# Sixteen of the 22 gate and value tiles of a gated feed-forward layer as seven block products (Strassen, Winograd's form) instead of eight

## The edit

Tiles 0 to 5 of each layer are made as before. For each of tiles 6 to 21 the gate and the value tile together are seen as a product of 2 x 2 blocks: weights A11, A12 (gate, first and second half of the 1024 inputs), A21, A22 (value), and activations B11, B12, B21, B22 (input half, token half), already multiplied by gain and rstd. Seven products of 4 x 3 = 12 matmuls each take the place of eight, 84 matmuls for a tile pair. They are A11 B11, A12 B21, S2 T2, S1 T1, S3 T3, S4 B22 and A22 T4, in this order, each in a PSUM bank of its own.

- Once in a layer DVE makes the eight normed tiles, POOL the four sums T1 to T4 (128 x 1040), and ACT and DVE split the seven operands.
- For each tile pair POOL makes four sums of weight blocks (S1 to S4, 128 x 512 each) and two of their lower parts (S2 and S1); S1 and S2 have their places in the second half of W's slots, where their lower parts are then written too, so the next pair's S1 and S2 are made after PE's fourth product, S3's after the fifth, S4's after the sixth. ACT makes the upper parts of A11 and A12 (one copy), S1 to S4 and A22; DVE the other lower parts.
- The results: ACT copies the first product out of PSUM; DVE adds the banks in four operations, and ACT begins the convolution (first tap and bias), DVE ends it.
- Tiles of the down projection's operand are split later, since their places hold operands of the products until the last tile pair; loads of weights and the gather of the next layer's pages follow the new signals.

The core of the diff:

```diff
 QI_T, XP_T, Q_T, PM_T, WO_T, GV_T = 0, 4, 8, 12, 16, 24
-DN_T = GV_T + 2 * NF
+TILED = 6
...
+        HB = KD // 2 * HT
+        WB = KD // 2 * P
+        normed = yR[:, TILED * TOK:(TILED + KD) * TOK].rearrange("p (k f t) -> p k f t", k=KD, f=2)
+        B11, B12, B21, B22 = (normed[:, 4 * a:4 * a + 4, f, :] for a in range(2) for f in range(2))
+        T3, T2, T1, T4 = (yR[:, at:at + HB].rearrange("p (k t) -> p k t", t=HT)
+                          for at in ((TILED + KD) * TOK + HB * n for n in range(4)))
+        OPERANDS = [B11, B21, T2, T1, T3, B22, T4]
+        def pieces(*parts):
+            return [flat[n][:, a:a + HT * ks].rearrange("p (k t) -> p k t", t=HT) for n, a, ks in parts]
+        OPH = [pieces((n, a, 4)) for n, a in (("NAT", 0), ("QQ", 256), ("QQ", 256 + HB), ("hT", 0), ("hT", 2 * HB),
+                                              ("moR", 0), ("moR", 2 * HB))]
+        OPL = [pieces(("NAT", HB, 2), ("kid", 0, 2)), pieces(("kT", 0, 2), ("kiT", 0, 2)),
+               pieces(("QQ", 256 + 2 * HB, 4)), pieces(("hT", HB, 4)), pieces(("hT", 3 * HB, 4)),
+               pieces(("moR", HB, 4)), pieces(("moR", 3 * HB, 4))]
+        def piece(of, k):
+            n = 4 // len(of)
+            return of[k // n][:, k % n, :]
...
+        W_flat = W[:, :, :].rearrange("p s n -> p (s n)")
+        WSH = [flat["QZC"][:, WB * n:WB * n + WB] for n in range(4)] + [flat["SQ"][:, WB * n:WB * n + WB] for n in range(3)]
+        WSL = [flat["XPb"][:, 0:WB], flat["XPb"][:, WB:2 * WB], flat["W"][:, 2048:2048 + WB],
+               flat["W"][:, NF * P + 2048:NF * P + 2048 + WB], flat["XPb"][:, 2 * WB:3 * WB],
+               flat["XPb"][:, 3 * WB:4 * WB], flat["QQ"][:, 256 + 12 * HT:256 + 12 * HT + WB]]
+        S2W, S1W = W_flat[:, 2048:2048 + WB], W_flat[:, NF * P + 2048:NF * P + 2048 + WB]
+        S3W, S4W = XPb_flat[:, 2 * WB:3 * WB], XPb_flat[:, 3 * WB:4 * WB]
+        P1C = QQ[:, 3888:3888 + HT]
...
+                def mixed_operands(which):
+                    for n in which:
+                        if n == 0:
+                            wait_alone(gp, *hlo_ready(l, 3 * KD))
+                        elif n in (1, 3):
+                            wait_alone(gp, *w_sum(l, (1, 2)[n // 2]))
+                        out, a, b, op = ((T3, B22, B12, ALU.subtract), (T2, T3, B11, ALU.add), (T1, B11, B12, ALU.subtract),
+                                         (T4, T2, B21, ALU.subtract))[n]
+                        nc.gpsimd.tensor_tensor(out, a, b, op).then_inc(w_sum.sem, 1)
...
+                def sums_of_weights(n, u, r):
+                    gate = W[:, u, 0:1024]
+                    val = W[:, u, 1024:2048]
+                    wait_alone(gp, w_in_slot[u].sem, l * w_in_slot[u].per + (r * 16 + 16 * (dmas_before(C_GV - 2 + u) + 1)))
+                    wait_alone(gp, w_val_slot[u].sem, l * w_val_slot[u].per + (r * 16 + 16))
+                    first = isinstance(n, int) and n == TILED
+                    for at, out, a, b in ((0, S1W, val[:, 0:WB], val[:, WB:]), (1, S2W, gate[:, 0:WB], S1W),
+                                          (2, S3W, gate[:, 0:WB], val[:, 0:WB]), (3, S4W, gate[:, WB:], S2W)):
+                        if not first:
+                            wait_alone(gp, *part_mm(l, n * 7 + ((4, 4, 5, 6)[at] - 7 * (TILED + 1))))
+                        elif at == 0:
+                            wait_alone(gp, *rstd_ready(l, 4))
+                        if at in (1, 3):
+                            wait_alone(gp, *w_sum(l, n * 6 + (4 + (0, 1, 1, 2)[at] - 6 * TILED)))
+                        nc.gpsimd.tensor_tensor(out, a, b, ALU.add).then_inc(w_sum.sem, 1)
+                    wait_alone(gp, *w_sum(l, n * 6 + (8 - 6 * TILED)))
+                    wait_alone(gp, *wsh_ready(l, n * 6 + (3 - 6 * TILED)))
+                    nc.gpsimd.tensor_tensor(WSL[2], S2W, WSH[2], ALU.subtract).then_inc(w_sum.sem, 1)
...
+                for i in range(3):
+                    conv_kept(i, i % 2)
+                mixed_operands((0, 1))
+                conv_kept(3, 1)
+                mixed_operands((2, 3))
+                conv_kept(4, 0)
+                sums_of_weights(TILED, 0, TILED // 2)
+                conv_kept(5, 1)
+                with gp.Fori(TILED // 2, NF // 2 - 1) as r:
                     for u in range(2):
+                        sums_of_weights(r * 2 + (u + 1), 1 - u, r + u)
                         conv_kept(r * 2 + u, u)
+                sums_of_weights(NF - 1, 1, NF // 2 - 1)
+                for i in (NF - 2, NF - 1):
+                    conv_kept(i, i % 2)
...
+                def fewer_products(i, first=False):
...
+                    for m, bank in enumerate((4, 5, 6, 1, 3, 2, 0)):
+                        if m == 0:
+                            if first:
+                                pe.wait_ge(*val_used(l, 2))
+                            else:
+                                at(part_sum, 3, 1 - 3)
+                            at(wsl_ready, 4, 1)
+                        elif m == 2:
+                            at(w_sum, 6, 4 + 5)
+                        elif m == 3:
+                            if first:
+                                pe.wait_ge(*gate_ev(l, i))
+                            else:
+                                at(part_sum, 3, 3 - 3)
+                            at(w_sum, 6, 4 + 6)
+                        elif m == 4:
+                            pe.wait_ge(*(val_used if first else gate_ev)(l, i))
+                            at(wsl_ready, 4, 2)
+                        elif m == 5:
+                            at(wsl_ready, 4, 3)
+                        elif m == 6:
+                            at(wsl_ready, 4, 4)
+                        pe.wait_ge(*hlo_ready(l, 3 * KD + m + 1))
+                        for k in range(KD // 2):
+                            hi, lo = WSH[m][:, P * k:P * k + P], WSL[m][:, P * k:P * k + P]
+                            xhi, xlo = piece(OPH[m], k), piece(OPL[m], k)
+                            for n, (w, v) in enumerate(((hi, xhi), (hi, xlo), (lo, xhi))):
+                                last = mm(ps[:, bank, 0:HT], w, v, start=(k == 0 and n == 0),
+                                          stop=(k == KD // 2 - 1 and n == 2))
+                        last.then_inc(part_mm.sem, 1)
+                fewer_products(TILED, True)
+                fewer_products(TILED + 1)
+                with pe.Fori(TILED // 2 + 1, NF // 2) as r:
                     for u in range(2):
-                        gate_and_value(r * 2 + u, u, r * 2 + u)
+                        fewer_products(r * 2 + u)
...
                 def down_bank_free(m):
-                    if m == 2:
+                    if m < 2:
+                        pe.wait_ge(*part_sum(l, 3 * FEWER - 2))
+                    elif m == 2:
+                        pe.wait_ge(*part_sum(l, 3 * FEWER))
+                    elif m == 3:
...
+                def upper_sums(n, u, r, which):
+                    first = isinstance(n, int) and n == TILED
+                    for w in which:
+                        if w in (A1, A22):
+                            if w == A22:
+                                act.wait_ge(w_val_slot[u].sem, l * w_val_slot[u].per + (r * 16 + 16))
+                            else:
+                                act.wait_ge(w_in_slot[u].sem,
+                                            l * w_in_slot[u].per + (r * 16 + 16 * (dmas_before(C_GV - 2 + u) + 1)))
...
+                        if w == A1:
+                            upper(flat["QZC"][:, 0:2 * WB], W[:, u, 0:2 * WB], wsh_ready)
+                        else:
+                            upper(WSH[{S1: 3, S2: 2, S3: 4, S4: 5, A22: 6}[w]],
+                                  {S1: S1W, S2: S2W, S3: S3W, S4: S4W, A22: W[:, u, 3 * WB:4 * WB]}[w], wsh_ready)
+                def first_copied(i):
+                    act.wait_ge(*part_mm(l, i * 7 + (1 - 7 * TILED)))
+                    if not (isinstance(i, int) and i == TILED):
+                        act.wait_ge(*part_sum(l, i * 3 + (1 - 3 * (TILED + 1))))
+                    copy(P1C, ps[:, 4, 0:HT]).then_inc(part_ev.sem, 1)
...
+                def conv_begun(i, u):
...
+                    nc.scalar.activation(CV[:, u, SEQ:TOK], cs[:, :, 0], ACT.Identity, bias=col(102), scale=col(36))
+                    nc.scalar.activation(CV[:, u, 0:SEQ], G[:, u, 0:SEQ], ACT.Identity, bias=col(102), scale=col(36)
+                                         ).then_inc(part_ev.sem, 1)
...
+                def fewer_pair(i, u, r):
+                    upper_sums(i, u, r, (A22,))
+                    first_copied(i)
+                    gate_tile(i - 1, 1 - u, False)
+                    upper_sums(i + 1, 1 - u, r + u, (A1, S1, S2, S3))
+                    conv_begun(i, u)
+                    upper_sums(i + 1, 1 - u, r + u, (S4,))
+                fewer_pair(TILED + 1, 1, TILED // 2)
+                with act.Fori(TILED // 2 + 1, NF // 2 - 1) as r:
```

(216 more changed lines are left out.)

78 lines of the change are left out of this document (60 added, 18 removed).

## What the kernel has to compute

```python
def conv_ffn(h, buf, w_gate, w_val, conv_w, conv_b, w_down):
    g = h @ w_gate
    T = g.shape[1]
    ext = jnp.concatenate([buf, g], axis=1)
    c = conv_b + sum(ext[:, j:j + T] * conv_w[j] for j in range(CONV_WIDTH))
    y = (jax.nn.gelu(c, approximate=True) * (h @ w_val)) @ w_down
    return y, ext[:, -(CONV_WIDTH - 1):]
# layer: h2 = rms_norm(x, g_pre_ffn);  x = x + rms_norm(conv_ffn(h2, ...), g_post_ffn)
```

## Baseline

| | before |
|---|---|
| median of 3 runs | 1456.55 us (1453.98 to 1457.76) |
| the profiled execution: time, span | 1455.18 us, 1453.4 us |
| granted TensorE clock, mean | 0.972 |
| PE busy | 1341.3 us (92%), 9828 matmuls |
| DVE busy | 813.4 us (56%) |
| ACT busy | 490.3 us (34%) |
| POOL busy | 201.1 us (14%) |

### Its profile

How to read it: one execution, slowest core, us unless ns; L and a number is a source line. 1 busy time by engine, 2 the same in 40 slices (tenths; PEclk the granted TensorE clock), 3 DMA queues, 4 the chain that set the end, 5 groups by cost and what they waited for, 6 DMA issues and landing times. The chain is left out here.

```text
span 1453.4 us, 26151 instructions
## 1 busy us (share of the span) xinstructions
PE 1341.3 (92%) x9828; PEld 1222.5 (84%) x9828; DVE 813.4 (56%) x1836; ACT 490.3 (34%) x977; POOL 201.1 (14%) x250
## 2 busy tenths in 40 slices
PE   5898977997999999999998978789899999999997
PEld 4775755797999999999977657559889999999997
DVE  2458777527655555823353687774476555566223
ACT  5322146534322222522352212664442222225231
POOL 1000464005000000110010025610230000000001
PEclk9999979999999999999999999799999999999998
DMA  8980112021332222372287001200222222222321
GB/s 318 230 136 0 37 41 88 1 88 45 102 101 87 87 97 90 142 265 105 82 127 124 30 30 47 62 28 30 87 72 89 87 94 94 87 98 81 119 84 60
DMA packets 51940, 133.28 MB, mean 92 GB/s; under 512 B 6559, under 2 KB 29951, under 8 KB 44783
## 3 DMA queue, kind: packets, MB, share of 16 engines
q1 hardware_dynamic: 48463, 115.33, 27.7%
q0 software_dynamic: 3392, 16.81, 3.3%
HBM read 119.94 MB, written 12.82 MB: 91 GB/s over the span
## 5 line engine op out<-in xcount | busy, mean ns | idle before, releaser
L932 PE MATMUL ps<-moR_r,W_r 128*128 128x260 f32 x1376 | 285.1, 283 | 0.0
L932 PEld LDWEIGHTS ps<-moR_r,W_r 128*128 128x128 f32 x1376 | 215.1, 188 | 0.0
L932 PE MATMUL ps<-hT_r,QZC_r 128*128 128x260 f32 x864 | 178.1, 283 | 0.0
L932 PE MATMUL ps<-moR_r,SQ_r 128*128 128x260 f32 x704 | 147.4, 284 | 2.4 <-DVE W_r L2221 2.4
L932 PE MATMUL ps<-hT_r,SQ_r 128*128 128x260 f32 x704 | 145.8, 281 | 0.0
L932 PE MATMUL ps<-moR_r,QZC_r 128*128 128x260 f32 x672 | 139.3, 284 | 1.0 <-DVE hT_r L2243 0.8
L932 PEld LDWEIGHTS ps<-hT_r,QZC_r 128*128 128x128 f32 x864 | 135.0, 188 | 0.0
L932 PEld LDWEIGHTS ps<-moR_r,SQ_r 128*128 128x128 f32 x704 | 110.8, 189 | 2.8 <-DVE W_r L2221 2.8
L932 PEld LDWEIGHTS ps<-hT_r,SQ_r 128*128 128x128 f32 x704 | 110.4, 188 | 0.0
L2315 DVE TENSOR_TENSOR SEL<-ps,rstd 128x520 f32<-128x520 f32 x44 | 30.8, 699 | 141.6 <-PE ps L932 137.6
L932 PEld LDWEIGHTS ps<-moR_r,QZC_r 128*128 128x128 f32 x672 | 105.3, 189 | 2.3 <-DVE hT_r L2243 2.3
(11 more groups left out here) (377 smaller groups left out, 3067.1 us busy)
## 6 DMA issues: line engine op xcount, KB each, us to landing
W<-in_w_gates SPq DMA_DIRECT2D x44, 512.0 KB, 3.4
W<-in_w_vals SPq DMA_DIRECT2D x44, 512.0 KB, 3.4
W<-in_w_downs SPq DMA_DIRECT2D x16, 1024.0 KB, 5.0
W<-in_w_pairs SPq DMA_DIRECT2D x12, 1024.0 KB, 5.9
yR<-pages_by_slot SPq DMA_DIRECT2D x16, 512.0 KB, 16.2
W<-in_w_outs SPq DMA_DIRECT2D x8, 1024.0 KB, 4.9
W<-in_w_downs SPq DMA_DIRECT2D x16, 384.0 KB, 6.2
pages_by_slot<-moR SPq DMA_DIRECT2D x4, 1024.0 KB, 5.9
```

The source lines that it names most:

```text
L932: last = mm(ps[:, banks[f], 0:HT], w(k), half(x(k), f), start=(k == 0 and n == 0), stop=(k == nk - 1 and n == 2))
```

## A guess before measuring

PE was taken to bound the gate and value stage. 46.4 us of matmuls saved, less 6 for POOL's loop and 7 for entry and later splits, gave 33 us off: 1423 us, range 1409 to 1440.

## Measured

New time over old: 1.030, so slower.

The changed kernel takes 1499.39 us (median of 4 runs, 1495.96 to 1503.45) where the kernel before takes 1456.01 us: a ratio of 1.030, 95% interval 1.027 to 1.033. The profiled execution has a span of 1497.5 us against 1453.4 us. The 384 matmuls are gone (9444 instead of 9828), and still 43 us were lost.

What follows compares the result with a forecast made beforehand.

Steps and rivals of the forecast that it cites:

- matmuls saved: Gate and value stage, bound by PE: 12 of 96 matmuls fewer per pair, 1.45 us, 46.4 us for 32 pairs.
- entry and exit: Entry into the first pair (operand splits) and later splits of the down projection's operand: 3 to 4 us a layer, 7 in all.
- the loop's size: Five POOL operations, then PE's products three and four: 10.0 to 10.5 us; 0.2 us lost in each of 30 pairs, 6 us.
- The strongest way to the other side: POOL's sums at 1.7 us beside busy DVE, loop 12.3 us, kernel about 1485 us; chance of slower 0.05.
- DVE's load: DVE's work in each tile pair: about 8.2 us, fitting into 10.14 us with 2 us to spare.

## Afterwards

### Why the prediction was wrong

The prediction was 1423 us, from 46.4 us of matmuls saved, 6 us lost to a loop of GpSimd's operations, and 7 us for entry and exit. Measured were 1499.4 us against 1456.0. In the same terms the runs show 46.4 us saved, about 54 lost in the steady pairs, and about 35 in the entries, the first pairs and the end: 43 us slower.

- **The main cause: DVE and POOL take turns.** Each tile pair gives POOL six operations of 512 columns that read SBUF, beside a DVE whose splits and convolution read two inputs from SBUF. The prediction took both at the lengths that they have alone; in the kernel before POOL does next to nothing in this stage (0.38 us in 23). Side by side they lengthen each other: POOL's 1.27 us became 1.30 to 2.27 us in a steady pair (1.57 on average), DVE's 1024-column subtraction from 1.22 to 1.70 us, an 8-column one from 0.22 to 1.25 us. With DVE's two-input operations cut to 16 columns, and POOL's work untouched, POOL's took 1.29 us again, the pair 10.30 us instead of 11.87, and the kernel 1443.1 us instead of 1499.4. Of these 56 us the steady pairs make up 30 x 1.57 = 47; the rest can in part be DVE's own shorter work. In the steady pairs it wasn't the amount of DVE's work: with POOL's sums cut, and DVE's work whole, a pair took 10.06 us. The Trainium skill, page "SBUF — State Buffer", section "Who interferes with whom", says of this that a VectorE instruction with two SBUF inputs contends with a GpSimd instruction that reads SBUF, since its second input comes through the shared read interface. The trace agrees: an 8-column operation that began at 505.37 us ended at 506.62, as POOL's running one did at 506.60, and DVE's reads out of PSUM with one input in SBUF kept their 0.69 us.
- **The matmuls saved: right.** With POOL's sums cut to 16 columns a pair took 10.06 us, 12 x 0.12 us less than the 11.5 of before, and PE never stood still in 120 us. The change from product to product, each with its own bank, cost PE nothing besides.
- **The failed step, the loop's size.** The prediction named the loop that sets the pair (from PE's fourth product over five operations of POOL to the next pair's third) and put it at 10.0 to 10.5 us with 1.27 us for each operation. Without the turns, in the kernel with DVE's two-input operations cut, it measured 10.30 us, within that. With them the five took 7.72 us instead of 6.42 and a pair 11.87 us: not 0.2 us over PE's own time but 1.8, in 30 pairs 54 us instead of 6. So the mechanism was right, and the term mis-sized by the length of POOL's operations beside a busy DVE. That alone eats the 46.4 us.
- **The strongest way to the other side was the one that came.** It was put at 1485 us with POOL's operations at 1.7 us and given a chance of one in twenty. The operations averaged 1.57 us ((94.9 + 107.9 + 44.4 + 54.6) / 192), and the pair was shorter than the 12.3 us that it gave, yet the time went beyond 1485, since entry, first pairs and end cost 35 us and not 7. It was derived from a scatter of POOL's 260-column adds, 0.73 to 1.72 us in the kernel before, where a cause was to be had: the longest lies in a stretch where DVE splits weights with two inputs in SBUF, and there DVE's 1024-column subtraction takes 1.70 us instead of 1.22. In the pairs the same overlap was to be expected every time. The chance was far too low.
- **Entry and exit: the second term that failed, mis-sized fivefold.** They were put at 3 to 4 us in a layer, for operands split one behind the other. A layer lost 21.6 us in all. With the saving (23.2) added and the steady pairs (15 x 1.81 = 27.2 us) taken off, 17.6 us are left, an estimate. Seven of them are the four sums T1 to T4 on POOL: DVE's convolution of tile 3 waits for them, 10.4 us instead of 2.7, and PE in layer 0 then stands still for 4.8 us and runs at a granted clock of 0.50, the level of 1.2 GHz, for its first 5 us afterwards, which costs about 2.5 us more (24 matmuls at 0.22 us instead of 0.12). With the four sums made by DVE the entry (the 60.8 us in layer 0 up to the end of tile 5's gate product) took 53.7 us, and the kernel took 1492.8 us. The rest lies in the first pairs, where three pairs took 43.0 us and with POOL's sums cut 30.6 (5.4 of these 12.4 us are in the 27.2 already), and behind the last pair; all but about 3 us of it went when POOL's sums were cut. What the down projection's later splits cost by themselves was not measured.
- **DVE's load: right alone, wrong together.** It was put at 8.2 us in a pair. With POOL's sums cut it was 7.5 us in 10.1; in the changed kernel DVE is 10.7 us of 11.87 busy (107.66 of 120 us), the difference being mostly waits for its turn, which the profile counts as busy.

With POOL's sums cut and T1 to T4 on DVE the kernel took 1422.6 us, where the prediction had put the whole change; that the two numbers meet is chance, as the terms behind them differ. It is what this form of the seven products would give if the sums cost nothing on POOL; it says nothing on whether they can be had so cheaply. What some 5 us outside the changed stretches are, in the versions with T1 to T4 on DVE, stays open.

### What to carry to other kernels

Work that is moved to an idle GpSimd isn't free when the VectorE beside it reads two inputs from SBUF: take the operations of both engines as one queue, and add up their times in a stage. The sum errs to the safe side: 7.7 us of POOL and about 5.7 of DVE's two-input operations (an estimate from their lengths in the runs where the other engine's part was cut) fitted into a pair of 11.87 us here. Then look in the trace for a tiny operation with a long time, which is one that waits for its turn. Where a buffer is made from the last products' leavings and needed by the next ones, write down the loop of waits, and ask for its length with the operations as they will be side by side, not as they are alone. Here the loop, undisturbed, took 10.30 us against PE's own 10.06; POOL's part of it, longer by a fifth (7.72 us for 6.42), was enough to make the change a loss.

### What the runs showed of the hardware

- A VectorE operation with two inputs in SBUF ends only when GpSimd's running one has ended: 8 columns took 1.25 and, beside one of 1040 columns, 2.36 us, where they take 0.22. Out of PSUM with one input in SBUF it doesn't wait: 0.68 to 0.70 us for 520 columns in all 96 such sums of the changed kernel's pairs.
- VectorE's tensor-scalar operation, with one tensor input and its scalars read from SBUF, waits too: in the entry one of 512 columns took 1.94 us and one of 8 columns 2.42 us, where they take 0.55 and 0.28.
- GpSimd's operations lengthen in the same way: 1.29 us for 512 columns with VectorE's part cut, up to 2.28 beside it.
- As PE stood still for 4.8 us (399.4 to 404.2), the granted clock fell from 1.00 to 0.50 (1.2 GHz) at about 403 us. It was back at 1.00 (2.4 GHz) by 410, and until then a matmul started every 0.22 us instead of every 0.12.
